# A spare half slot for weights, later copies, other fillers and one wait moved in an encoder trunk on eight cores

## The chip, the cores and the metric

The kernel runs on one Trainium2 chip, on 8 cores, each with its own copy of the program. A core has TensorE (matrix products), VectorE, ScalarE and GpSimd, SyncE (SP), which here only starts DMAs, and 16 DMA engines between the device memory and the on-chip memory (SBUF). Products land in the eight banks of PSUM. The engines run side by side and meet through semaphores. No core talks to another. The metric is the device time in microseconds of the slowest core.

## The reference

What is computed is a stack of two layers on x of 512 tokens by 1024 channels, in float32:

```
for i in range(2):
    x = x + 0.5 * swiglu(rmsnorm(x, g[i, 0]), w_gate, w_up, w_down)   # FFN, width 2816
    u = rmsnorm(x, g[i, 1]) @ w_in[i]                                  # 1024 -> 2048
    y_attn = sliding window attention, 8 heads of 64, window 128 = 2 chunks, a sink per head
    y_conv = silu(layernorm(causal_dwconv31(u_ca * sigmoid(u_cg))))
    y_sc   = u_sb * causal_dwconv3(u_sc * u_sx)
    x = x + (concat(rms(y_attn), rms(y_conv), rms(y_sc)) * g_grp) @ w_out[i]
    x = x + 0.5 * swiglu(rmsnorm(x, g[i, 2]), w_gate, w_up, w_down)    # FFN
out = rmsnorm(x, g_final)
```

with swiglu(h) = (silu(h @ w_gate) * (h @ w_up)) @ w_down. The weights are 165 MB and each core reads them all.

## The kernel before, in words

**Tiling of tokens.** A core returns one chunk of 64 tokens. Since attention and convolutions look back, it also carries the chunks before: 128 tokens in the tile xa (the previous chunk and its own) and, for the first FFN and first mixer alone, 64 more in xb, the halo. The phases (PHASES) are FFN 0, mixer 0, FFN 1, FFN 2, mixer 1, FFN 3. FFN 0 works on the 128 full tokens and the halo (f in STACKED and in FULL), FFN 1 and 2 on 128 tokens, FFN 3 on the last 64 alone.

**The stream of weights.** All weights are one stream of 80 units in the order of use, each of two halves, so halves 0 to 159. A half is 1 MB (128 x 2048 float32) but for the last down unit of an FFN, with half of that. An FFN has 17 units (11 wide ones for gate and up, 6 down ones), a mixer 6 (4 in, 2 out). Halves 0 to 33 belong to FFN 0, 34 to 45 to mixer 0, 46 to 79 to FFN 1, 80 to 113 to FFN 2, 114 to 125 to mixer 1, 126 to 159 to FFN 3. SP issues one DMA per half, in this order (line 479), from one queue; ahead of it it waits until the half that used the slot before has been read (half_free: half_done or unit_done, both given by TensorE).

**Slots.** SBUF has 20 half slots (HALVES). A half needs one for its raw weights. A half of a unit in SPLIT needs a second one for its rounded copy, for which a slot is kept from AHEAD = 4 halves before its use on. home_plan (line 105) hands out slots while the program is built: at each half p the slots of half p - 1 come free, first the copies due are given a slot, then as many raw halves as leave room for all copies. RAW_BEFORE and HI_BEFORE are the halves whose reading a load or a copy must wait for.

**Two ways to multiply.** Units in DIRECT (the first of FFN 0, 1 and 2, both mixers, FFN 3) are multiplied in plain float32; the trace records each such product as two MATMULs. All others are split: ScalarE rounds the raw half to float32r (line 584, high_upto), VectorE subtracts (line 863, low_upto) in place, and TensorE takes three float32r products for each weight tile: high x by high w (line 1262), high x by low w (line 1263), low x by high w (line 1264). The halo in FFN 0 is stacked, high and low parts in one tile xs of 128 columns, two products (lines 1268 and 1269). full_half_as_ready (lines 1289 to 1295) is the same for the first split unit.

**The order of each engine** is written out by hand. In wide unit i of an FFN ScalarE first makes all copies up to the first half of the unit two further on, and only then waits for unit i and does its silu (line 665), then brings the transposed hidden tile of the block before out of PSUM (line 636). VectorE does likewise: low parts first (863), then the product of silu and up (line 947) into h_a, in the halo's case an addition into t_b (line 956) and its product (line 967), then the low part of the hidden tile. TensorE transposes the hidden tile of a block (turn_hidden) behind the first unit of the next block. Ahead of down unit 0 of FFN 0 (down, from line 1422) TensorE waits for sb_ready, the last addition of the halo out of the banks 2 and 3, into which the halo's down products go.

**Between phases** x is transposed in two halves (turn_x, turn_x_half, line 1218), each as soon as VectorE has added its half of the phase's result (x_ready; lines 991 and 1192); VectorE multiplies with the gain out of PSUM (line 874) and TensorE begins the first unit, which is direct (line 1325). v is the stage number: 0, 2, 3, 5 for the FFNs, 1 and 4 for the mixers. keep_busy (line 1226) puts filling products, whose result nobody reads, into an unused bank: 3 ahead of stage 2, 6 ahead of and 3 behind the transposes of stage 5, and 4, 6 (mixer 1 alone) and 3 in the mixers. In FFN 3 the products are at line 1327 (wide) and 1441 (down), and L1621 and L1604 are the mixers' projections.

## Time and profile before

| what | value |
|---|---|
| median of 2 runs | 557.75 us (557.16 to 558.34) |
| the profiled execution, its own time | 558.87 us |
| its span on the slowest core, 5 | 557.0 us |
| spans of the eight cores | 553.1 to 557.0 us |
| TensorE busy | 531.0 us, 95% |
| VectorE, ScalarE, GpSimd busy | 344.9, 271.6, 14.2 us |
| DMA | 165.41 MB, 297 GB/s over the span |

The span goes from the first to the last instruction of a core; the device time has 1.9 us more around it. Busy shares are means over six phases with different limits; the page's 40 slices (13.9 us each) and the table of stretches show which phase has which limit. Matmuls overlap, so a matmul's duration (0.39 us) is longer than the distance from one to the next; the distance is what counts for the time.

### The profile page before, as it was taken

To read this page: it belongs to the slowest core of one execution; us is meant where nothing else is said; L and a number is where in the kernel's file an instruction comes from. 1 tells how busy PE (TensorE), PEld (TensorE's weight loads), DVE (VectorE), ACT (ScalarE), POOL (GpSimd) and SP (SyncE) were. 2 spreads that over 40 slices of the span, in tenths; PEclk is the share of its full clock that TensorE was granted. 3 is DMA by queue.
4 is the path that set the end of the run, shared out by engine and by line. 5 is a ranking of instruction groups with operands and counts; after the bars stand their busy time and mean duration, and the time that the engine had idled before them with its cause. 6 is when DMAs were issued, how large, how long until landed. Compare 5 with 4: busy or idle time off the path is not lost.

```text
span 557.0 us, 6037 instructions; the slowest of 8 cores (553.1 to 557.0 us)
## 1 busy us (share of the span) xinstructions
PE 531.0 (95%) x2353; PEld 357.9 (64%) x2353; DVE 344.9 (62%) x407; ACT 271.6 (49%) x292; POOL 14.2 (3%) x45
## 2 busy tenths in 40 slices
PE   4999999999999998999999999999999999999963
PEld 2588888878885445558888885888888446433320
DVE  1488567665442396369989857999884385531203
ACT  1776646654412226077778738777762226122111
POOL 0000000000000000100000000000000002000000
PEclk9999999999999999999999999999999999999998
DMA  8999999975648997228999999999999999999991
GB/s 253 342 335 333 339 338 327 342 247 189 224 191 249 342 345 271 70 82 264 339 340 342 343 339 331 334 341 346 342 345 338 335 337 342 328 335 341 331 324 43
DMA packets 23965, 165.41 MB, mean 297 GB/s; under 512 B 2688, under 2 KB 2816, under 8 KB 4736
## 3 DMA queue, kind: packets, MB, share of 16 engines
q1 hardware_dynamic: 23776, 164.62, 87.4%
q10 hardware_dynamic: 160, 0.39, 0.3%
q8 instruction: 19, 0.31, 0.2%
q14 instruction: 10, 0.08, 0.1%
HBM read 164.74 MB, written 0.26 MB: 296 GB/s over the span
## 4 chain that ended last, share of the span: by engine, by line
PE 87%; DMA 7%; DVE 3%; SPq 1%; issue 1%; ACT 0%; POOL 0%; DVEq 0%; ACTq 0%; POOLq 0%
PE bank L1262 15%; PE bank L1264 14%; PE bank L1263 14%; PE bank L1325 8%; DMA w_raw<-in_stream 7%; PE bank L1349 6%; PE bank L1269 5%; PE bank L1268 5%; PE bank L1327 5%; PE bank L1218 3%; PE bank L1361 3%; PE bank L1604 2%; PE bank L1621 1%; PE bank L1441 1%; PE bank L1289 1%; PE bank L1292 1%
## 5 line engine op out<-in xcount | busy, mean ns | idle before, releaser
L863 DVE TENSOR_TENSOR w_r<-w_raw,w_r 128x2048 fp32r<-128x2048 f32 (+1 forms) x96 | 211.1, 2222 | 54.6 <-ACT w_r L584 54.3
L584 ACT CAST w_r<-w_raw 128x2048 fp32r<-128x2048 f32 (+1 forms) x96 | 177.7, 1860 | 60.0 <-PE bank L1264 29.4
L1262 PE MATMUL bank<-w_r,xh 128*128 128x512 f32 x216 | 85.2, 394 | 0.0
L1264 PE MATMUL bank<-w_r,xl 128*128 128x512 f32 x216 | 84.2, 390 | 0.0
L1263 PE MATMUL bank<-w_r,xh 128*128 128x512 f32 x216 | 84.2, 390 | 0.0
L1262 PE MATMUL bank<-w_r,acth 128*128 128x512 f32 x132 | 52.8, 400 | 1.1 <-DVE t_b L956 1.1
L1264 PE MATMUL bank<-w_r,actl 128*128 128x512 f32 x132 | 52.1, 395 | 0.0
L1263 PE MATMUL bank<-w_r,acth 128*128 128x512 f32 x132 | 52.1, 395 | 0.0
L956 DVE TENSOR_TENSOR t_b<-bank,t_b 64x512 f32<-64x512 f32 x22 | 15.3, 695 | 51.8 <-ACT t_b L676 51.6
L1264 PEld LDWEIGHTS bank<-w_r,xl 128*128 128x128 f32 x216 | 40.5, 188 | 8.5
L1262 PEld LDWEIGHTS bank<-w_r,xh 128*128 128x128 f32 x216 | 40.6, 188 | 8.4
L1263 PEld LDWEIGHTS bank<-w_r,xh 128*128 128x128 f32 x216 | 40.6, 188 | 8.1
L1325 PE MATMUL bank<-w_raw,junk 128*128 128x512 f32 x96 | 43.4, 598 | 0.5 <-DVE junk L874 0.4
L1327 PE MATMUL bank<-w_raw,xb 128*64 128x512 f32 x176 | 39.6, 596 | 2.2 <-issue 1.2
L676 ACT COPY t_b<-bank 64x512 f32<-64x512 f32 x22 | 12.7, 578 | 48.5 <-PE bank L1327 38.3
L1349 PE MATMUL bank<-w_raw,junk 128*128 128x512 f32 x64 | 32.0, 649 | 2.8 <-DMA w_raw<-in_stream 2.8
L1022 DVE SCALAR_TENSOR_TENSOR conv<-z_t,par,conv 128x128 f32<-128x128 f32 (+1 forms) x120 | 28.1, 309 | 6.1 <-ACT conv L734 6.0
L1269 PE MATMUL bank<-w_r,xs 128*128 128x512 f32 x80 | 31.1, 389 | 0.0
L1268 PE MATMUL bank<-w_r,xs 128*128 128x512 f32 x80 | 31.1, 389 | 0.0
L1325 PEld LDWEIGHTS bank<-w_raw,junk 128*128 128x128 f32 x96 | 17.4, 190 | 20.7 <-issue 20.7
L1262 PEld LDWEIGHTS bank<-w_r,acth 128*128 128x128 f32 x132 | 24.8, 188 | 6.9 <-DVE t_b L956 1.2
L1327 PEld LDWEIGHTS bank<-w_raw,xb 128*64 128x64 f32 x176 | 12.7, 137 | 24.8 <-issue 22.7
(181 smaller groups left out, 558.7 us busy)
## 6 DMA issues: line engine op xcount, KB each, us to landing
w_raw<-in_stream SPq DMA_DIRECT2D x150, 1024.0 KB, 18.5
w_raw<-in_stream SPq DMA_DIRECT2D x12, 512.0 KB, 11.7
xa<-in_x_a SPq DMA_DIRECT2D x1, 512.0 KB, 3.5
xb<-in_x_b SPq DMA_DIRECT2D x1, 256.0 KB, 9.7
gfin<-in_g_final ACTq DMA_DIRECT2D x1, 256.0 KB, 9.5
out<-junk SPq DMA_DIRECT2D x1, 128.0 KB, 2.3
out<-junk ACTq DMA_DIRECT2D x1, 128.0 KB, 2.7
par<-in_par SPq DMA_DIRECT2D x1, 115.5 KB, 3.3
```

The source lines that it names most:

```text
L584: nc.scalar.copy(rounded[hi_home(n, q)][:, e], raw[home(n, q)][:, e]).then_inc(hi_ready, 1)
L863: nc.vector.tensor_tensor(rounded[home(n, q)][:, e], raw[home(n, q)][:, e], rounded[hi_home(n, q)][:, e].bitcast(F32), ALU.subtract).then_ ...
L1022: nc.vector.scalar_tensor_tensor(out=conv[:, c, 0:T], in0=z_t[:, c, o + t:o + t + T], scalar=cols(C_DW + (m * TAPS + t) * CT + c), in1=con ...
L1218: return nc.tensor.transpose(out, src, i)
L1262: nc.tensor.matmul(o, high, wh, start=first, stop=False)
L1263: nc.tensor.matmul(o, high, wl, start=False, stop=False)
L1264: return nc.tensor.matmul(o, lo, wh, start=False, stop=last)
L1268: nc.tensor.matmul(o, both, wh, start=first, stop=False)
L1269: return nc.tensor.matmul(o, both, wl, start=False, stop=last)
L1325: mm = nc.tensor.matmul(out, x_t[:, k, :], w[k], start=k == 0, stop=k == KD - 1)
L1327: mm = nc.tensor.matmul(out[BY_TURNS[k % 2], :], x_t[:, k, :], w[k], start=k < 2, stop=k >= KD - 2)
L1349: mm = nc.tensor.matmul(bank[i % 2][:, :], xg[:, k, :], w[k], start=k == 0, stop=k == KD - 1)
```

## The change

It has five parts. (1) A 21st half slot, SPARE, in memory where the halo tile acts (and a region beside it) lies. It may be used from half 46 (SPARE_FROM) to half 113 (SPARE_UNTIL = 114), FFN 1 and FFN 2. Its first load also waits for x_ready 4, the end of mixer 0. A list of free slots now skips it for halves from 114 on. (2) For the halves 46 to 55 (CLOSE_UNTIL = 56), five units, of which the first is direct, a slot for the copy is kept from 3 halves before the use instead of 4. (3) The fillers are products of 128 x 128 by 512 columns of float32r out of xh instead of 128 x 128 by 128 columns of plain float32 out of par, without a wait, and in stages 2, 3 and 4 two more stand between the transposes of the two halves of x. (4) The wait for sb_ready in down unit 0 of FFN 0 stands behind the products of the full tile for the first half and ahead of those of the halo. The wait for hbl_ready is made only where halo products follow. (5) The tiles in SBUF are laid out anew: xs and its plain view move next to the region of FFN and mixer tiles, the region has 2 x FT tiles instead of 3 x FT less 8, and what doesn't fit (probs, soft) goes to the start of the spare slot.

```diff
+SPARE, SPARE_FROM, SPARE_UNTIL = HALVES, 2 * UF[1], 2 * UM[1]
+CLOSE_UNTIL = 2 * UF[1] + 10
...
-    starts = [max(0, h - AHEAD + 1) for h in copies]
+    starts = [max(0, h - (AHEAD if h >= CLOSE_UNTIL or h < 2 * UF[1] else AHEAD - 1) + 1) for h in copies]
     held = [sum(1 for h, s in zip(copies, starts) if s <= p <= h) for p in range(total)]
+    room = [HALVES + (SPARE_FROM <= p < SPARE_UNTIL) - held[p] for p in range(total)]
     free = [(None, s) for s in range(HALVES)]
+    def take(half):
+        for i, (_, s) in enumerate(free):
+            if s != SPARE or half < SPARE_UNTIL:
+                return free.pop(i)
...
+        if p == SPARE_FROM:
+            free.append((None, SPARE))
         while copied < len(copies) and starts[copied] <= p:
-            hi_before[copies[copied]], hi_home[copies[copied]] = free.pop(0)
+            hi_before[copies[copied]], hi_home[copies[copied]] = take(copies[copied])
             copied += 1
-        limit = min([total] + [later + HALVES - held[later] for later in range(p, total)])
-        while loaded < limit:
-            raw_before[loaded], raw_home[loaded] = free.pop(0)
+        limit = min([total] + [later + room[later] for later in range(p, total)])
+        while loaded < limit and any(s != SPARE or loaded < SPARE_UNTIL for _, s in free):
+            raw_before[loaded], raw_home[loaded] = take(loaded)
+            if raw_home[loaded] == SPARE and raw_before[loaded] is None:
+                raw_before[loaded] = SPARE_FROM - 1
             loaded += 1
...
                         sp.wait_ge(*half_free(*divmod(RAW_BEFORE[2 * n + q], 2)))
+                    if RAW_HOME[2 * n + q] == SPARE:
+                        sp.wait_ge(x_ready, 2 * VM[0] + 2)
...
-            filler = par[:, C_DW - 32:C_DW - 32 + P]
+            filler = xh[:, 4:8, :].rearrange("p k t -> p (k t)")
             def keep_busy(n, b):
-                pe.wait_ge(par_in_s, 16)
                 for _ in range(n):
-                    nc.tensor.matmul(bank[b][:, 0:P], filler, filler, start=True, stop=True)
+                    nc.tensor.matmul(bank[b][:, :], xh[:, 4, :], filler, start=True, stop=True)
...
                     for h in range(2):
+                        if v >= 2 and h == 1:
+                            keep_busy(2, 0)
                         turn_x_half(v, h)
...
                 def down(j, do_halo=True, do_full=True):
-                    if f == 0 and j == 0:
-                        pe.wait_ge(sb_ready, PART_NO[f, WIDE_UNITS - 1] + 1)
...
-                        if stacked:
+                        if stacked and do_halo:
                             pe.wait_ge(hbl_ready, BLOCKS * STACK_NO[f] + j + 1)
...
+                            if f == 0 and (j, q) == (0, 0):
+                                pe.wait_ge(sb_ready, PART_NO[f, WIDE_UNITS - 1] + 1)
                             for k, h in group if stacked and do_halo else ():
```

The rest of the diff is the new layout:

```diff
-        xs = sb("xs", [P, KD, P], F32R)
...
+        junk = sb("junk", [P, D])
+        acts_at = nc.sbuf_base - JUNK_TILES * P * 4
+        REST = (FT - JUNK_TILES) * P * 4
+        rest = sb("rest", [P, REST // 4])
+        spare_at = nc.sbuf_base - REST
+        xs = sb("xs", [P, KD, P], F32R)
...
+        SIZE = 2 * FT * P * 4
+        raw.append(nc.alloc_sbuf_tensor_at(f"w_raw{SPARE}", [P, HALF_UNIT], F32, offset=spare_at))
+        rounded.append(nc.alloc_sbuf_tensor_at(f"w_r{SPARE}", [P, HALF_UNIT], F32R, offset=spare_at))
+        acts = nc.alloc_sbuf_tensor_at("acts", [P, FT, P], F32R, offset=acts_at)
```

## Rows read from the trace of the kernel before

**Rows 1.** The page, busy shares and 40 slices: TensorE, its granted clock, DMA, its rate.

```profile
PE 531.0 (95%) x2353; PEld 357.9 (64%) x2353; DVE 344.9 (62%) x407; ACT 271.6 (49%) x292; POOL 14.2 (3%) x45
...
PEclk9999999999999999999999999999999999999998
DMA  8999999975648997228999999999999999999991
GB/s 253 342 335 333 339 338 327 342 247 189 224 191 249 342 345 271 70 82 264 339 340 342 343 339 331 334 341 346 342 345 338 335 337 342 328 335 341 331 324 43
```

**Rows 2.** The table of cores, a late and an early one.

```profile
core 2: 553.1 us, clock 0.995
...
core 5: 557.0 us, clock 0.997
```

**Rows 3.** Waits of TensorE, line <- what ended them: total, times, longest us.

```profile
PE bank L1441 <- DMA w_raw<-in_stream: 3.6, 5, 1.1
...
PE bank L1327 <- issue: 1.2, 1, 1.2
...
PE bank L1327 <- DMA w_raw<-in_stream: 1.0, 1, 1.0
```

**Rows 4.** Stretches: length, busy us (instructions) by engine, PEclk, DMA share, GB/s.

```profile
241.10:250.30 9.20, 9.20 (x29) 5.10 (x28) 7.06 (x5) 9.20 (x8) 0.73 (x2) 1.00 0.00 1
...
256.00:335.00 79.00, 79.00 (x357) 64.73 (x356) 65.92 (x40) 53.32 (x37) 0.00 (x0) 1.00 1.00 334
335.00:431.00 96.00, 95.62 (x418) 75.57 (x417) 80.84 (x50) 67.34 (x48) 0.73 (x2) 1.00 1.00 339
...
481.00:527.00 46.00, 45.99 (x222) 16.46 (x222) 10.74 (x16) 11.99 (x21) 0.73 (x2) 1.00 1.00 332
527.00:549.00 22.00, 16.06 (x72) 4.74 (x70) 2.73 (x5) 1.72 (x4) 0.00 (x0) 1.00 0.73 253
```

**Rows 5.** Timeline of TensorE, its last matmuls: start, length, line, what, idle before.

```profile
545.22 3.65 PE L1441 MATMUL bank<-w_raw,last_h 128*64 128x512 f32 x16 [0.43 <-DMA w_raw<-in_stream]
```

**Rows 6.** Timeline around the idle DMA: VectorE at mixer 0's end, SP's next load.

```profile
238.44 0.75 DVE L1192 SCALAR_TENSOR_TENSOR xa<-bank,gr,xa 128x512 f32<-128x512 f32 x1 [2.58 <-PE bank L1621]
...
250.26 0.33 SPq L479 DMA_DIRECT2D w_raw<-in_stream  x1
```

**Rows 7.** Timeline at the first down unit of FFN 0.

```profile
119.80 0.69 DVE L956 TENSOR_TENSOR t_b<-bank,t_b 64x512 f32<-64x512 f32 x1
...
120.55 0.51 PE L1262 MATMUL bank<-w_r,acth 128*128 128x512 f32 x1 [1.08 <-DVE t_b L956]
```

**Rows 8.** Timeline of TensorE in the first split unit of FFN 1.

```profile
248.25 1.07 PE L1292 MATMUL bank<-w_r,xl 128*128 128x512 f32 x4
249.16 1.07 PE L1295 MATMUL bank<-w_r,xh 128*128 128x512 f32 x4
```

**Rows 9.** Timeline of TensorE, the six fillers of mixer 1.

```profile
464.13 1.60 PE L1226 MATMUL bank<-par 128*128 128x128 f32 x12
```

**Rows 10.** Timeline of TensorE at the start of stage 3.

```profile
336.07 0.66 PE L1218 MATMUL bank<-ident,xa 128*128 128x128 f32 x4 [0.35 <-DVE xa L991]
336.76 0.67 PE L1325 MATMUL bank<-w_raw,junk 128*128 128x512 f32 x1
```

**Rows 11.** Loads of line 479, issued from 250 to 300 us.

```profile
DMA to landing us min/median/max: 6.0/10.1/12.5
```

**Rows 12.** Timeline of ScalarE, VectorE and TensorE in the first units of FFN 1.

```profile
242.44 5.49 ACT L584 CAST w_r<-w_raw 128x2048 fp32r<-128x2048 f32 x3
...
244.35 11.10 DVE L863 TENSOR_TENSOR w_r<-w_raw,w_r 128x2048 fp32r<-128x2048 f32 x5 [2.14 <-ACT w_r L584]
...
253.06 1.92 ACT L584 CAST w_r<-w_raw 128x2048 fp32r<-128x2048 f32 x1 [0.83 <-PE bank L1295]
255.37 0.74 DVE L947 SCALAR_TENSOR_TENSOR h_a<-bank,rs,h_a 128x512 f32<-128x512 f32 x1
...
258.23 0.60 PE L1218 MATMUL bank<-ident,h_a 128*128 128x128 f32 x4
```

More of the change, by code:

```diff
@@ L239, in at @@
                 size *= n
-            t = nc.alloc_sbuf_tensor_at(name, shape, dt, offset=start + offset[0])
+            if offset[0] + size > SIZE and offset[0] <= SIZE:
+                offset[0] = SIZE + 1
+            place_at = start + offset[0] if offset[0] <= SIZE else spare_at + offset[0] - SIZE - 1
+            t = nc.alloc_sbuf_tensor_at(name, shape, dt, offset=place_at)
             offset[0] += size
-            assert offset[0] <= (END if name == "acts" else SIZE)
+            assert offset[0] <= SIZE + 1 + REST
             return t
@@ L246, in encoder_trunk @@
         actl = at("actl", [P, FT, P], F32R)
-        acts = at("acts", [P, FT, P], F32R)
         offset[0] = FT * P * 4
@@ L299, in stored @@
             return stream[start:start + P * size].rearrange("(p c) -> p c", p=P)
-        landed = [sem(f"landed{s}") for s in range(HALVES)]
+        landed = [sem(f"landed{s}") for s in range(HALVES + 1)]
         quarter_landed = [sem("quarter_landed0"), sem("quarter_landed1")]
@@ L395, in encoder_trunk @@
         RAW_HOME, HI_HOME, RAW_BEFORE, HI_BEFORE = home_plan()
-        loads_into = [0] * HALVES
+        loads_into = [0] * (HALVES + 1)
         LANDED = {}
```

8 lines of the change are left out of this document (3 added, 5 removed).

## The prediction

> **What bounds the kernel now.** I read the page first. TensorE is busy 531.0 of 557.0 us at a granted clock of nine tenths or more in every slice but the last, and the DMA line is at 9 but for the first slice and slices 9 to 19 of 40 [rows 1]. So there are two candidates, and they have to be told apart by stage. The table of cores comes next: the time is that of the slowest core, and core 5 ends 3 to 4 us behind the first one [rows 2]. The waits of TensorE then show how little is left to win on it: 3.6 + 1.0 us for weights in the last FFN, another 1.2 us beside them that the trace calls issue, and one stall of 1.1 us for the halo tile t_b in the first FFN [rows 3, 7].
>
> The stretches show the rest. From 241.1 to 250.3 us the DMA moves 1 GB/s, that is nothing, while TensorE is 9.20 of 9.20 us busy. From 256 us on it stands at a share of 1.00 and 334 to 339 GB/s, through the second and third FFN, and TensorE loses nothing there. In the last stretch, 527 to 549 us, TensorE is busy for only 16.06 of 22 us [rows 4]. The last matmuls end near 548.9 us (the row that starts at 545.22 us and takes 3.65 us), so 22.00 - 16.06 - 0.13 = 5.8 us of it are stalls, and each ends with a landing of weights [rows 4, 5]. That is the reading on which everything hangs: the DMA is the bound from 250 us to the end, hidden until 527 us behind a stock of loaded halves that shrinks because TensorE takes a half in about 2.8 us (12 products, four of which take 249.16 - 248.25 = 0.91 us [rows 8]; transposes between) and the DMA needs 1.0486 MB / 339 GB/s = 3.09 us for one [rows 4]. Any load that goes into the idle stretch before 250 us pulls the whole tail forward, until TensorE itself is the bound there.
>
> Numbers of halves below: unit n has halves 2n and 2n + 1, so 46 to 79 are the second FFN, 80 to 113 the third, 114 to 125 the second mixer, 126 to 159 the last FFN.
>
> **The moved wait.** In unit down 0 of the first FFN TensorE waits for sb_ready before all products. The row shows VectorE's addition into t_b from 119.80 us for 0.69 us and TensorE starting at 120.55 us after 1.08 us of idling [rows 7]. After the change the 12 products of the full tile come first, at 0.2275 us each [rows 8], 2.7 us, and the addition ends long before the halo products. Nothing is queued behind the wait but those. **-1.1 us**, for TensorE and, since the loads are released by TensorE, for all DMAs after it too. The guard on the hbl_ready wait drops a wait that is already satisfied: 0.
>
> **The fillers.** A filler was a plain float32 product of 128 columns, recorded as two instructions: twelve records (six fillers) take 1.60 us [rows 9], 0.26 us each. A new one is a float32r product of 512 columns, 0.23 us by [rows 8]. The nine between the transposes and the first projection of the second mixer lie on TensorE's path (they follow each other without idling): 9 x 0.03 = **-0.3 us**. The others run in time in which TensorE waits for VectorE anyway. Six fillers are new, two between the transposes of the two halves of x at the start of stages 2, 3 and 4. In stage 3 the second four transposes start at 336.07 us after 0.35 us of idling for VectorE, and the first product of weights at 336.76 us [rows 10]. Two fillers take 0.46 us: 0.1 us more than the gap. In stage 4 the pattern repeats, in stage 2 a wait for VectorE behind the transposes takes them in. Bounds: 0 if all fits, 6 x 0.23 = 1.4 us if no gap took any. I take the end near the row, **+0.2 us**. Their other effect would be on the clock. The rows show 1.00 in all five stretches, that of the stage-3 transposes (335 us) and 527 to 549 us with its stalls among them [rows 4]; so there is nothing to win. The Trainium skill (TensorE: Matmul & The Clock Gate, Part 4: PE-mode transpose) says that transposes do not count as activity of the array in the way that products do; by that rule the stretch of transposes and waits would be where the clock falls and fillers would gain something. The trace does not agree: it has 1.00 there, so the sum has 0 for it.
>
> **The spare slot.** I ran the slot plan of both versions. Before, load 64 waits for half 48, 65 for 49, 66 for 50, and so on with 16 halves between. After, load 64 waits for half 44, whose last product lies two plain float32 products (0.9 us) before the end of the first mixer's projection, which released VectorE at 238.4 us [rows 6]; and 65 goes to the spare slot behind half 45 and x_ready 4, which VectorE gives at 238.44 + 0.75 = 239.2 us; 66 to 69 wait for 48 to 51. One slot more and, in five units, one copy fewer in stock make two halves. So two loads of 3.09 us are issued at about 237.5 and 239.3 us instead of 250.26 us [rows 6] and one half later, and run in the 9.2 us of idle DMA; they even end before load 66 is released at 250.3 us. SP's wait for x_ready delays nothing: the next load waits for half 48 anyway. That puts the DMA 2 x 3.09 = **6.2 us** ahead.
>
> Does it stay ahead? From 70 on a load waits for the half 17 before it instead of 16, one half (2.7 us) of the two. It is issued 2.7 us earlier than before while the DMA is 6.2 us earlier, so the time from issue to landing shrinks by 3.5 us. Before, it had a minimum of 6.0 us (the load at 250.26 us, into an empty queue) and a median of 10.1 us in 250 to 300 us [rows 11]. 10.1 - 3.5 = 6.6 us is still over 6.0, so the queue just keeps something to do. Bounds for what is lost to holes there: 0, and one half, 3.1 us (the one that the copies held is given back at half 70). I take 0.5 us. In the last FFN the plans have the same distance of 20 halves. DMA side of the end: -1.1 - 6.2 + 0.5 = **-6.8 us**.
>
> **The copies one half later.** Halves 48 to 55 of the second FFN are rounded by ScalarE (1.92 us) and subtracted by VectorE (11.10 us for five, 2.2 us each), and each rounding now waits for one half more. Only one of them has no room. ScalarE ran three roundings from 242.44 us in one go [rows 12]. After the change half 50 waits for half 47, which ends at 247.5 us (the next unit's second four products start at 248.25 us [rows 8]); 51 runs from 250.3 us (half 48, whose end released the load at 250.26 us), 52 from 253.0 us (unit 24 done, which released the rounding at 253.06 us before [rows 12]) to 254.9 us. VectorE has 52's low part at 257.2 us and then the product into h_a, 0.74 us, until 257.9 us; before, that product started at 255.37 us. TensorE wants it for the transposes at 258.23 us [rows 12]. The low parts of 50 to 55 come 1.0 us or more before their products. Since the rounding of the half two units ahead now also waits for the end of the unit, ScalarE's silu comes up to 1.9 us later there; its reader has a unit of 24 x 0.2275 = 5.5 us. 0 by this replay, with 0.3 us of room at the tightest point; bounds 0 and four units of 1.92 + 2.29 us. I take **+0.2 us**.
>
> **The new layout.** Halo tiles, xs and the mixer's probabilities move in SBUF; no instruction changes its shape. The spare slot is filled only behind the first mixer and is read last by half 111, before the second. 0.
>
> **The end.** With all stalls of the tail gone TensorE is the bound: -1.1 - 0.3 + 0.2 + 0.2 - 5.8 = -6.8 us. The DMA side gives -6.8 us as well, so the two limits fall together, and neither has something to spare. The profiled execution took 558.87 us (557.0 of span, 1.9 around it): 558.87 - 6.8 = **552.1 us**. It was 1.1 us above the median of the runs, 557.75 us; but what varies there is largely the tail that goes, and I keep 552.1 us for the median.
>
> **Rivals.**
> - **The DMA runs dry at half 70.** The second half of the gain is given back, since 70 waits for 53. For it: 6.6 against 6.0 us is little, and the 16 DMA engines do not run level. Against it: the share of 1.00 in 256 to 335 us. Then -1.1 - 3.1 = -4.2 us, 554.7 us, up to 556 with unlucky holes.
> - **The change does not do what it says**: the two loads are issued early, but what they gain does not reach the end (the memory gives less while all eight cores fill their holes at the same moment), or SP is held elsewhere. Only the moved wait counts: 557.7 us. Against it: in the second slice, when all eight cores load, the rate is 342 GB/s [rows 1].
> - **Slower: the roundings are late.** ScalarE now rounds ahead of the silu at each of the units 24 to 27, VectorE's product follows, and TensorE stands at the transposes of the hidden tile. From 1.7 us per unit (6.8 / 4) it takes the whole gain; with 2.0 us, four times, the time is 552.1 + 8 = 560.1 us. For it: VectorE worked without a pause for 11.10 us there [rows 12]. Against it: the replay, and the copies go back to the old distance at half 56.
> - **The clock.** Denser fillers and no stalls on eight cores; each hundredth of mean clock lost on 531.0 us costs 5.3 us, so from 0.013 on the gain is gone, and at 0.02 the time is 562.7 us. The trace speaks against it: with eight cores in dense products core 5 has 1.00 in each stretch and a mean of 0.997 [rows 2, 4]. The Trainium skill (TensorE: Matmul & The Clock Gate, Part 1: The HAM clock gate) states a peak-current limit that lowers a die's clock once three of its cores run dense matmuls; this trace shows the dense load without it.
>
> **How the numbers follow.** Forecast 0.70; dry at half 70, 0.16; only the wait, 0.07; late roundings, 0.05; clock, 0.02. The range takes the forecast and the first rival. Down to 550.3 us: no hole, no late copy, fillers free (-0.9), and a slowest core that starts 0.9 us earlier than core 5 did. Up to 556.0 us. Left out are 0.14 of rivals and 0.04 of the forecast's own tails. Over 2% (what a measurement of this kernel can tell from no change) would be under 546.6 or over 568.9 us: no case reaches the first, the last two only at their far ends. So 0.01 faster, 0.97 within, 0.02 slower.
>
> **What would show each step.** The wait of the first down product on t_b is gone, and the row at 119.8 us moves by nothing but what follows it by 1.1 us. Two DMA issues stand near 236 to 238 us, and the stretch without traffic before 250 us falls from 9.2 to about 3 us. The DMA share stays 1.00 from 256 us on; a lower share between 262 and 300 us is the first rival. ScalarE's roundings in units 24 to 27 wait for the end of a unit; a wait of TensorE's transposes on h_a there is the slower rival. In the tail TensorE's waits for weights fall from 5.8 us to under 1 us. The prediction is wrong if they stay above 2 us, or if they go and the end does not come earlier by as much.

## The result and the profile after

The kernel after the change takes 554.12 us (median of 11 runs, 552.28 to 572.48); the kernel before, run beside it, 559.32 us (10 runs, 557.16 to 592.03). A few executions of both kernels (four of the ten before, one of the eleven after) are some per cent longer, at a lower granted clock on some cores, and the comparison leaves them out. The ratio of the compared runs is **0.9917, 95% interval 0.9901 to 0.9933**: 4.6 us faster, with an interval that leaves out 1, but under the 2% that the forecast set as its mark. The forecast was 552.1 us with a range of 550.3 to 556.0 us; the time lies 2 us above it, beside the 554.7 us of the first rival. The profiled execution took 553.53 us against 558.87 us before, 5.3 us less.

The page of the kernel after, busy shares and slices (rows 1 are those of before), and below it lines of its table of cores.

```profile
PE 531.8 (96%) x2327; PEld 356.6 (65%) x2327; DVE 345.5 (63%) x407; ACT 272.1 (49%) x292; POOL 14.2 (3%) x45
...
PEclk9999999999999999999999999999999999999999
DMA  8999999975667998187999999999999999999992
```

```profile
core 1: 551.6 us, clock 0.998
...
core 4: 549.7 us, clock 0.997
```

TensorE is busy for as long as before, 531.8 against 531.0 us, at the same clock. The cores now end 549.7 to 551.6 us after their start; before it was 553.1 to 557.0 us [rows 2], so the slowest core gained more than the median one. What is gone is idle time at the end. The waits of TensorE, kernel after, in the form of rows 3:

```profile
PE bank L1468 <- DMA w_raw<-in_stream: 1.5, 1, 1.5
PE bank L1379 <- DMA w_raw<-in_stream: 1.5, 1, 1.5
...
PE bank L1292 <- DVE w_r L892: 0.8, 1, 0.8
```

L1468 is the down product of the last FFN (L1441 before): one wait of 1.5 us where there were five of 3.6 us together, with 2.2 us more at its wide units. L1379 stands here for the first product of weights of all, at 8.82 us in FFN 0, which waits for the first load (2.8 us in before, L1349). L1292 waits at 32.59 us, in FFN 0 too. Neither belongs to a step of the change. The stretches of rows 4, kernel after, with the one from 256 us cut in two (length, busy us and instructions of PE, PEld, DVE, ACT, POOL, then PEclk, DMA share, GB/s):

```profile
241.10:250.30 9.20, 9.20 (x29) 5.15 (x28) 6.60 (x5) 7.76 (x7) 0.73 (x2) 1.00 0.59 201
256.00:270.00 14.00, 14.00 (x68) 11.59 (x67) 13.40 (x9) 12.24 (x9) 0.00 (x0) 1.00 0.94 290
270.00:300.00 30.00, 30.00 (x138) 24.80 (x137) 28.57 (x18) 23.64 (x17) 0.00 (x0) 1.00 1.00 327
...
527.00:549.00 22.00, 14.95 (x72) 4.58 (x68) 6.27 (x10) 3.89 (x9) 1.33 (x3) 1.00 0.56 193
```

And the two in the middle, kernel before:

```profile
256.00:270.00 14.00, 14.00 (x68) 11.60 (x66) 13.39 (x9) 10.62 (x8) 0.00 (x0) 1.00 0.99 300
270.00:300.00 30.00, 30.00 (x138) 24.83 (x137) 26.93 (x17) 23.64 (x17) 0.00 (x0) 1.00 1.00 344
```

The stretch ahead of 250.3 us, empty before, is now 0.59 full: the early loads are there. But from 270 to 300 us the DMA moves 327 GB/s where it moved 344, a loss of 17 GB/s x 30 us = 0.51 MB, half a half, while its share still reads 1.00; the share alone would have hidden it. It is so on every core: 323 to 330 GB/s after, 339 to 344 before. The landings of the loads issued from 256 to 300 us say the same (before 9.0, 10.3, 12.5; the 6.0 us of rows 11 belong to the load at 250.26 us alone):

```profile
DMA to landing us min/median/max: 6.8/7.9/10.7
```

A wait list does not show where the time of TensorE went otherwise. I took the start of the same matmul in each kernel, counted from each core's first product of weights, and the median of the eight cores:

| us | before | after | e5 | e6 | e7 | e8 |
|---|---|---|---|---|---|---|
| mixer 0 begins | 164.31 | 164.12 | 163.92 | 161.91 | 161.94 | 164.07 |
| stage 3 begins | 327.68 | 327.43 | 327.24 | 324.60 | 324.57 | 327.35 |
| FFN 3 begins | 472.77 | 472.54 | 472.40 | 469.10 | 468.93 | 472.40 |
| last product | 537.02 | 533.38 | 531.87 | 528.83 | 531.09 | 533.00 |
| FFN 3, start to last product | 64.43 | 60.81 | 59.41 | 59.39 | 61.99 | 60.87 |

Two things stand out. After is only 0.2 us ahead at mixer 0, although the moved wait alone should have given 1.1 us. And FFN 3 takes 60.8 us, 1.4 us over the 59.4 us that it takes in two kernels of the study without stalls. The DMA's own state can be had too: the bytes that the queue of weights has moved at some moment, and the end of the stream if the rest went at 340 GB/s, counted from the first product of mixer 0's output projection (at about 221 us):

| projected end, us, read at | +35 (about 256 us) | +49 | +79 (about 300 us) | +249 |
|---|---|---|---|---|
| before | 318.1 | 319.6 | 319.5 | 319.9 |
| after | 312.0 | 314.0 | 315.3 | 316.1 |
| lead of after | 6.1 | 5.6 | 4.2 | 3.8 |

So the two halves (6.2 us) were won, and 2.0 us of them were gone by about 300 us.

### The profile page after: what moved, and what is told of

The parts are those of the page before. It is cut to its first block, busy times and chain, and to the rows that moved or that the text cites. A ratio compares the mean times of both kernels' runs of the same rounds, so it can differ in the third digit from the quotient of the medians.

```text
span 550.8 us, 5987 instructions; the slowest of 8 cores (549.7 to 551.6 us)
## 1 busy us (share of the span) xinstructions
PE 531.7 (97%) x2327; PEld 356.6 (65%) x2327; DVE 345.4 (63%) x407; ACT 271.6 (49%) x292; POOL 14.2 (3%) x45
## 4 chain that ended last, share of the span: by engine, by line
PE 84%; DMA 9%; DVE 3%; issue 1%; SPq 1%; ACT 1%; POOL 0%; DVEq 0%; ACTq 0%; POOLq 0%
PE bank L1292 15%; PE bank L1294 15%; PE bank L1293 14%; DMA w_raw<-in_stream 9%; PE bank L1355 8%; PE bank L1298 5%; PE bank L1299 5%; PE bank L1357 5%; PE bank L1379 4%; PE bank L1247 4%; PE bank L1634 2%; PE bank L1391 2%; PE bank L1651 1%; PE bank L1254 1%; PE bank L1468 1%
## 5 line engine op out<-in xcount | busy, mean ns | idle before, releaser
L1292 PE MATMUL bank<-w_r,xh 128*128 128x512 f32 x216 | 85.4, 395 | 0.3 <-DVE w_r L892 0.3
L1292 PE MATMUL bank<-w_r,acth 128*128 128x512 f32 x132 | 52.7, 400 | 0.0
L1292 PEld LDWEIGHTS bank<-w_r,xh 128*128 128x128 f32 x216 | 40.6, 188 | 9.2 <-issue 0.8
L1379 PE MATMUL bank<-w_raw,junk 128*128 128x512 f32 x64 | 31.1, 634 | 1.5 <-DMA w_raw<-in_stream 1.5
L1294 PEld LDWEIGHTS bank<-w_r,actl 128*128 128x128 f32 x132 | 24.9, 188 | 5.8
L1292 PEld LDWEIGHTS bank<-w_r,acth 128*128 128x128 f32 x132 | 24.8, 188 | 5.7
```

Of the source, the lines that this page charges most:

```text
L1292: nc.tensor.matmul(o, high, wh, start=first, stop=False)
L1294: return nc.tensor.matmul(o, lo, wh, start=False, stop=last)
L1379: mm = nc.tensor.matmul(bank[i % 2][:, :], xg[:, k, :], w[k], start=k == 0, stop=k == KD - 1)
```

## The experiments

Theories at this point. **Places**: the new layout puts xs, the halo's stationary tile, where TensorE reads it more slowly. **Holes**: from half 70 on a load waits for the half 17 before it, and most of one half is lost to a queue that runs partly dry. Rivals: the fillers or the clock cost the time; the early loads press on something else; the loss is in the tail alone.

One thing is needed to read the numbers: e1 to e4 and e9 to e12 ran on chips where with either kernel only cores 0 and 1 kept nearly the full granted clock (0.98 to 0.99 in the mean of the profiled executions) and the other six had 0.87 to 0.92. Their medians (e1 597.97, e2 598.72, e3 599.72, e4 598.76 against 598.51 us before; e9 607.63, e10 607.55, e11 606.56, e12 604.9 against 606.43 us) say nothing of the end of the kernels. The table of cores of e1, two cores of the same die:

```profile
core 1: 556.2 us, clock 0.981
core 2: 583.2 us, clock 0.916
```

I read these runs from cores 0 and 1, and only up to 480 us: their granted clock is 1.00 in each stretch of 20 us from 400 to 480 us and in each of 100 us before, and 0.87 to 0.95 behind it. For the end there is a hint and no more, the mean span of these two cores (without one long execution of e1) less that of the kernel before on the same chip: -1.5 and -0.7 us for e1 and e12, -2.1 for e2, -4.7 for e3, -1.0 and -2.7 for e4 and e11, -4.7 and -4.4 for e9 and e10, each uncertain by 0.9 to 1.8 us.

### The moved wait alone: e1 and e12

```diff
                 def down(j, do_halo=True, do_full=True):
-                    if f == 0 and j == 0:
-                        pe.wait_ge(sb_ready, PART_NO[f, WIDE_UNITS - 1] + 1)
...
+                            if f == 0 and (j, q) == (0, 0):
+                                pe.wait_ge(sb_ready, PART_NO[f, WIDE_UNITS - 1] + 1)
                             for k, h in group if stacked and do_halo else ():
```

The second of the two is the same kernel again.

> The kernel before with the moved wait alone; layout, slots, copies and fillers as before. If the new place of xs in SBUF is what took back the wait's gain (in the changed kernel each wide unit of the first FFN takes 0.10 us more, and the stacked products of xs are 0.232 us apart instead of 0.227 us), then here the wide units keep their steps of 10.09 and 9.20 us, the first mixer begins 1.1 us earlier measured from the first product, and the time is 1.1 us (0.2%) shorter. If the wait's gain is lost for another reason (a later wait that takes its place), the mixer begins 0.2 us earlier or less here too, and the time is the same.

> The kernel before with the moved wait alone, for its time on undisturbed cores. In the first run of it the first mixer began 0.5 to 1.5 us earlier, measured from the first product, on the two cores with full clock. Theory: the loads of the tail start when halves 42 and 43 and then 48 are free, so they come 1.1 us earlier too, and the time is 1.1 us less (0.2%). Rival: the loads do not follow TensorE by that much, the tail stalls 1.1 us longer and the time is the same.

Measured: the step from the last wide unit over the wait to the next unit falls from 11.14 to 9.99 us in both, 1.15 us less, as forecast (1.1). Mixer 0 begins at 163.31 and 162.73 us on cores 0 and 1 (e12: 163.21 and 163.79), before at 163.85 and 164.20. The wide units of FFN 0 take 9.99 and 9.20 us alternately, as before. TensorE's timeline on core 0 of e1 shows the full tile's products going out without a wait:

```profile
118.71 0.46 PE L1218 MATMUL bank<-ident,t_b 64*128 64x64 f32 x4
119.10 0.50 PE L1262 MATMUL bank<-w_r,acth 128*128 128x512 f32 x1
```

The shifts at mixer 0, 0.4 to 1.5 us, scatter with the first loads; the step does not. So the wait is worth its 1.15 us, and what took it back in the kernel after is something else. What it does to the end of the kernel stays open.

### Places of the tiles: e2, e3, e7

e2 is the kernel before with nine small tiles declared behind gr instead of ahead of h_a, which moves all later tiles down by their size (acth by 1664 bytes, from 195328 to 193664 of a partition, while xs stays; nothing else differs). e3 and e7 do the same to the kernel after; e7 is e3 on a chip where all eight cores had the full clock.

```diff
-        par = sb("par", [P, N_PAR])
-        ident = sb("ident", [P, P])
-        ones = sb("ones", [P, 1])
-        sums = sb("sums", [P, 2])
-        means = sb("means", [P, 2])
-        power = sb("power", [P, 2])
-        rs = sb("rs", [P, 2, 2])
-        rs_squared = sb("rs_squared", [P, 2])
-        rs_score = sb("rs_score", [P, 1])
         h_a = sb("h_a", [P, 2, WIDE])
...
         gr = sb("gr", [P, 3])
+        par = sb("par", [P, N_PAR])
...
```

> The kernel before with the small tiles (par, ident, ones, sums and the like, 373 numbers per partition) moved behind the large ones, so that h_a, t_b, acth, actl, acts and junk start at multiples of 64 bytes; before they started 20 bytes (mod 64) off. Theory place: a float32r product whose stationary tile starts off such a boundary takes 6 to 7 ns more. Then the down units' 396 products of acth and actl and 88 of acts come 0.227 us apart instead of 0.233 us: the down units of the second FFN take 5.46 instead of 5.60 us, TensorE's path gets shorter by about 0.9 us in each of the first three FFNs and 0.6 us more in the first; since the loads bound the end, the time falls by the part before 250 us, 1.5 us, or up to 3 us. Rival: the 0.10 us per wide unit come from something else in the changed layout (a neighbour in use at the same time); then the down units keep 5.60 us and the time is the same.

> The changed kernel with the same small tiles moved behind the large ones, so that xs and all hidden tiles start at multiples of 64 bytes. Theory place: the wide units of the first FFN go back from 10.19 and 9.31 to 10.09 and 9.20 us, the down units from 5.60 to 5.46 us, the first mixer begins 2.4 us earlier than in the changed kernel, and the time is 2 to 2.5 us under that of the changed kernel, 4.1 us less on TensorE's path. Rival: no step changes and the time is that of the changed kernel.

> The changed kernel with the places alone, a second time, for its time: the cores with full clock of the first run had the first mixer 2.4 us earlier and down units of 5.44 instead of 5.58 us. Theory: 2 to 2.5 us (0.4%) under the changed kernel, 1.2% under the kernel before, bound by the loads. Rival (the end follows TensorE): 4 us under the changed kernel.

Measured: in e2 the down units of FFN 1, whose stationary tile is acth, fall from 5.60 to 5.44 us; the wide units of FFN 0, with xs where it was, keep 9.99 and 9.20 us. In e3 the wide units of FFN 0 fall from the 10.09 and 9.31 us of after to 9.99 and 9.20, and the down units from 5.58 to 5.44. Mixer 0 begins at 162.09 and 161.99 us on cores 0 and 1, in after on the same cores of its chip at 164.92 and 164.45. e2 reaches stage 4 at 421.53 and 421.28 us, before at 423.58 and 423.98. With all cores at the full clock e7 reaches mixer 0 at 161.94 us and FFN 3 at 468.93 us, 3.6 us ahead of after. Its time is 551.7 us (551.2 to 551.88), ratio **0.9872 [0.9852, 0.9892]**: 2.5 us of the 3.6 arrive and not all, since the loads are now what is late: FFN 3 takes 61.99 us, 2.6 us of it stalls.

The expectations of e2, e3 and e6 speak of places by multiples of 64 bytes; that was wrong. Every place in question is a multiple of 32, most of 64. What the better places share is in the section on e9 and e10.

The products with xs, grouped by line and tile, 33 to 108 us (count | busy us, mean ns of one | idle before). Kernel before:

```profile
L1269 PE MATMUL bank<-w_r,xs 128*128 128x512 f32 x61 | 23.7, 389 | 0.0
L1268 PE MATMUL bank<-w_r,xs 128*128 128x512 f32 x61 | 23.7, 389 | 0.0
```

Kernel after:

```profile
L1298 PE MATMUL bank<-w_r,xs 128*128 128x512 f32 x60 | 23.7, 396 | 0.0
L1299 PE MATMUL bank<-w_r,xs 128*128 128x512 f32 x60 | 23.7, 394 | 0.0
```

e6 (below), which has e3's places:

```profile
L1299 PE MATMUL bank<-w_r,xs 128*128 128x512 f32 x62 | 24.1, 389 | 0.0
L1298 PE MATMUL bank<-w_r,xs 128*128 128x512 f32 x62 | 24.1, 389 | 0.0
```

389 against 394 to 396 ns is a small mark, but it is on each product, nothing waits, and the counts in the same window (61, 60, 62) go the same way. The products with xh in the same units, whose tile did not move, keep their 390 ns (before, then after):

```profile
L1263 PE MATMUL bank<-w_r,xh 128*128 128x512 f32 x64 | 24.9, 390 | 0.0
```

```profile
L1293 PE MATMUL bank<-w_r,xh 128*128 128x512 f32 x63 | 24.6, 390 | 0.0
```

So the loss goes with the tile and not with the stretch of time. From start to start a product with xs takes 0.227 against 0.232 us.

### The spare slot alone: e4 and e11

The kernel after with copies at the old distance throughout.

```diff
-    starts = [max(0, h - (AHEAD if h >= CLOSE_UNTIL or h < 2 * UF[1] else AHEAD - 1) + 1) for h in copies]
+    starts = [max(0, h - AHEAD + 1) for h in copies]
```

> The changed kernel with copies kept from 4 halves before their use everywhere, as before; the spare slot alone. The stock grows by one half instead of two at the start of the second FFN. If the end follows the loads, the 3.1 us of one half are missing before 256 us, but the holes behind it are smaller, since from half 70 on the plan is the same as in the changed kernel: by the bytes moved at 300 us it then stands 0 to 1 us behind the changed kernel, and the end comes 0 to 1 us later. If instead the holes are not the cause of the 2 us that the changed kernel lost between 256 and 300 us (a slower memory), the end comes 3 us later. If TensorE bounds the end, it comes at the same time.

> The changed kernel with all copies kept from 4 halves before their use, so the spare slot alone, for its time on undisturbed cores. The cores with full clock of the first run had 0.4 to 0.8 us less of loads done than the changed kernel at 300 us, and 3.1 us less at 256 us. Theory: the time is 0.5 us over that of the changed kernel, 0.7 to 0.8% under the kernel before. Rival (the closer copies are worth their half): 3 us over the changed kernel, 0.3% under the kernel before.

Measured on cores 0 and 1: the projected end of the stream read at +35 us is 315.0 (e4) and 315.2 us (e11) against 318.1 before: 3.1 and 2.9 us, one half. At +79 us it is 316.8 and 317.2, a lead of 2.7 and 2.3 us; at +249 us 318.1 in e4, about 2, and 319.8 in e11, whose chip also had the kernel of e12 behind there (322.8). e4 is thus 1.5 us behind after at +79 us, where 0 to 1 us was expected. The idle stretch is less full, 0.24 on core 0 of e4 and 0.44 on that of e11, against 0.59. Core 0 of e4:

```profile
241.10:250.30 9.20, 9.20 (x31) 5.63 (x30) 7.05 (x5) 9.20 (x8) 0.73 (x2) 1.00 0.24 99
256.00:270.00 14.00, 14.00 (x67) 11.61 (x66) 13.71 (x8) 10.60 (x10) 0.00 (x0) 1.00 0.97 300
```

So the spare slot is worth one half and keeps most of it up to 300 us. The closer copies give the second, and it is this second one that is lost: 6.1 less 3.1 is 3.0 us at +35, 4.2 less 2.7 is 1.5 us at +79. Each was expected to end 0 to 1 us behind after; at full clock that was not measured. By the account under "The sum" below, a lead of 2 us at +249 us would be a gain of about 2 us at the end, against the 3.6 us of after; that is an estimate.

### Closer copies through both FFNs: e5

If the loss comes from half 70 waiting for half 53, because the copies' slot is given back at half 56, then it goes when the copies stay close to the end of FFN 2.

```diff
-CLOSE_UNTIL = 2 * UF[1] + 10
+CLOSE_UNTIL = 2 * UM[1]
```

> The changed kernel with the copies kept from 3 halves before their use through the whole second and third FFN (CLOSE_UNTIL = 114) instead of in five units. Theory holes: the closer copies gained 3.1 us of transfer before 256 us and lost most of it until 300 us because from half 70 on each load waits for one half later again (spare slot alone: 3.0 us ahead of the kernel before at 256 us and 2.6 us at 300 us; changed kernel: 6 us and 3.5 to 4 us). Here loads 70 and on wait for the half 18 before them, the lead of 6 us stays through 300 us, and the end comes 1.5 to 2 us earlier than in the changed kernel, as long as TensorE doesn't wait for the copies. Rival: the memory, not the waits, slowed the loads there; then the bytes moved at 300 us are those of the changed kernel and the time is the same. Second rival: the roundings one half later make TensorE wait in both FFNs; then its waits for w_r or h_a appear and the time is longer.

Measured: 553.1 us (551.9 to 592.89, 4 runs), ratio **0.9898 [0.9867, 0.993]**. The projected end at +35, +49, +79 and +249 us is 311.9, 313.3, 313.2 and 314.5: the lead stays at 6.2 to 6.3 us up to 300 us and is 5.4 us at the end, against 4.2 and 3.8 in after. Two rows and the landings of its loads from 256 to 300 us (core 7) show it, 342 GB/s for 327 (338 to 346 over the eight cores), and 10.1 us from issue to landing for 7.9:

```profile
256.00:270.00 14.00, 14.00 (x67) 11.55 (x66) 12.97 (x9) 10.57 (x8) 0.00 (x0) 1.00 1.00 301
270.00:300.00 30.00, 30.00 (x139) 24.81 (x138) 27.35 (x16) 23.67 (x17) 0.00 (x0) 1.00 1.01 342
```

```profile
DMA to landing us min/median/max: 8.6/10.1/11.5
```

FFN 3 now takes 59.41 us, without a wait for weights on the slowest core, and the last product comes 1.5 us before after's. The holes are shown as the cause of the 1.4 us of stalls that after still has. The intervals of e5 and after overlap (their medians differ by 1 us), so it is the milestones that carry this, not the two times. It also says what copies one half later cost TensorE over 28 more split units: nothing, it is at FFN 3 at 472.40 us, after at 472.54.

### Both: e6

e5's line and e3's places in one kernel.

```diff
-CLOSE_UNTIL = 2 * UF[1] + 10
+CLOSE_UNTIL = 2 * UM[1]
...
-        par = sb("par", [P, N_PAR])
...
         h_a = sb("h_a", [P, 2, WIDE])
...
         gr = sb("gr", [P, 3])
+        par = sb("par", [P, N_PAR])
...
```

> The last one with the small tiles moved behind the large ones (places at multiples of 64 bytes) as well. Both gains add if the loads bound the end: the loads start 2.4 us earlier relative to the first product (TensorE is that much earlier at the first mixer) and keep 2 us more of their lead, so the end comes 4 us before that of the changed kernel, 1.6% under the kernel before. If TensorE is the bound by then, it has 4.1 us less work from the places, and the end comes at most 4 us earlier as well. Under 1 us of gain would speak against both.

Measured: **550.62 us** (548.75 to 572.58, 5 runs), ratio **0.9843 [0.9814, 0.9871]**, faster by less than 2%, with an interval below that of after (which begins at 0.9901), the best kernel of the study. The profiled execution took 549.09 us, the cores 545.6 to 546.3. Its page and the only wait for weights that it has in FFN 3:

```profile
PE 528.6 (97%) x2327; PEld 356.2 (65%) x2327; DVE 346.3 (63%) x407; ACT 272.1 (50%) x292; POOL 14.2 (3%) x45
```

```profile
PE bank L1468 <- DMA w_raw<-in_stream: 0.2, 1, 0.2
```

TensorE is busy for 3.2 us less than in after with the same 2327 instructions. That is the price of the places: over the eight cores it is 531.2 to 532.3 us in after and 530.7 to 532.3 in e5, which have the same places, and 527.8 to 529.1 in e7 and 527.6 to 528.6 in e6. The last product comes 4.55 us before after's: 3.4 us are there at the start of FFN 3, and FFN 3 itself is 1.4 us shorter (medians over cores, so they do not add up to the tenth). FFN 3 takes 59.39 us, so the end is now TensorE's (one core of the eight still has a stall of 1 us). The two causes add up: after less places (e7) 2.3 us, after less holes (e5) 1.5 us, both 4.55 us in the last product, more than the 3.8 of the sum, since with the places alone the loads become the limit.

### The old fillers: e8

The kernel after with keep_busy as before the change, and none between the transposes.

```diff
-            filler = xh[:, 4:8, :].rearrange("p k t -> p (k t)")
+            filler = par[:, C_DW - 32:C_DW - 32 + P]
...
+                pe.wait_ge(par_in_s, 16)
                 for _ in range(n):
-                    nc.tensor.matmul(bank[b][:, :], xh[:, 4, :], filler, start=True, stop=True)
+                    nc.tensor.matmul(bank[b][:, 0:P], filler, filler, start=True, stop=True)
...
-                        if v >= 2 and h == 1:
-                            keep_busy(2, 0)
```

> The changed kernel with the fillers of before (plain float32, 128 columns, out of par) and without the two between the transposes. Theory: the new ones gave 0.3 us in the second mixer and cost 0.0 to 0.2 us at the starts of stages 2 to 4, and the end follows the loads; so the time is the same within 0.3 us, and from the start of stage 5 to the end TensorE works as before. Rival: the new fillers keep TensorE's clock up; then the granted clock falls here around 220, 335, 431 or 470 us, and the time is longer.

Measured: 553.94 us (553.4 to 554.53, 4 runs), ratio 0.9913 [0.9892, 0.9935], the same as after's 0.9917; the milestones differ by 0.1 us up to FFN 3 and by 0.4 us in the last product, where its cores scatter by 3.6 us. The clock of its cores is 0.995 to 0.997 as in after. The fillers are worth nothing that can be measured, in time or in clock. In after six of them stand ahead of the transposes of the attention's probabilities:

```profile
463.95 1.65 PE L1254 MATMUL bank<-xh 128*128 128x512 f32 x6
465.54 0.46 PE L1247 MATMUL bank<-ident,probs 64*128 64x64 f32 x4
```

From start to start 1.59 us, 0.265 us each. In e8, 1.54 us for six of the old kind (463.30 to 464.84 us), 0.257 us each. A filler with 512 columns stands at 0.265 us, not at the 0.2275 us that I took from the split products.

### Small shifts of the places: e9 and e10

Both start from e6. e9 declares ones, sums, means and power ahead of h_a again, which moves the tiles behind them by 128 bytes (four tiles that take 32 bytes each); e10 puts a pad of 32 bytes there.

```diff
         xl = sb("xl", [P, KD, P], F32R)
+        sb("pad", [P, 8])
         h_a = sb("h_a", [P, 2, WIDE])
```

> The kernel with the long closer copies and the small tiles behind (e6), but four of the small tiles (128 bytes per partition together) put back ahead of h_a, so that all places behind them move by 128 bytes. The compiled program's addresses correct the earlier wording: every tile was at a multiple of 64 bytes all along; the fast xs lay at byte 181376 and 200832, the slow one at 202496; the fast acth at 204928, the slow one at 195328 and 206592. Fast ones are 128 over a multiple of 256, like all the weight slots and xh, slow ones are multiples of 256. If that is the rule, here (xs 200960, acth 205056, multiples of 256) wide units of the first FFN take 10.09 and 9.31 us again and down units of the second FFN 5.58 us. If the slow place is one of 768 over a multiple of 1024 instead, the steps stay at 9.99 and 9.20 us, and 5.44 us.

> The same with 32 bytes of padding ahead of h_a: xs at 200864, acth at 204960, 160 over a multiple of 256. If what counts is that the stationary tile lies as the weight slots do, modulo 256 or less, it is slow or in between (above 5.44 us for a down unit of the second FFN); if only multiples of 256 are slow, it is fast, 5.44 us.

Measured, with the places of the two tiles in bytes of a partition and the unit times of FFN 0 (wide) and FFN 1 (down):

| kernel | xs at | wide units, us | acth at | down units, us |
|---|---|---|---|---|
| before | 181376 | 9.99 / 9.20 | 195328 | 5.60 |
| after | 202496 | 10.09 / 9.31 | 206592 | 5.58 |
| e3, e6, e7 | 200832 | 9.99 / 9.20 | 204928 | 5.44 |
| e9 | 200960 | 10.09 / 9.31 | 205056 | 5.58 |
| e10 | 200864 | 10.11 / 9.30 | 204960 | 5.60 |

The products with xs on core 0 of e9 take longer again, in the same columns as above:

```profile
L1298 PE MATMUL bank<-w_r,xs 128*128 128x512 f32 x60 | 23.7, 396 | 0.0
L1299 PE MATMUL bank<-w_r,xs 128*128 128x512 f32 x60 | 23.7, 394 | 0.0
```

A shift by 128 and one by 32 bytes both bring back the whole loss. The places with the shorter units all lie 128 bytes over a multiple of 1024 (acth of e2 too, at 193664), the others 768, 256 and 160 over one. The slots of the weights, the other operand of these products, begin 128 over a multiple of 1024 as well, at 1152 + 8192 k, and xh (173184) too. Whether the place itself counts or its distance to the weights, and by which step, is not settled: the weights were moved in no run.

## Why the prediction was right or wrong

**What bounds the kernel: right.** The tail waits for loads, and loads brought forward into the idle stretch move it. FFN 3 became 3.6 us shorter in the median of the cores (64.43 to 60.81 us) while TensorE's busy time hardly changed (531.0 to 531.8 us).

**The moved wait: right, by itself.** 1.15 us for 1.1. The first down product starts at 120.44 us in after, ahead of the addition that it used to wait for (first TensorE's row, then VectorE's, kernel after):

```profile
120.44 0.50 PE L1292 MATMUL bank<-w_r,acth 128*128 128x512 f32 x1
...
120.85 0.69 DVE L985 TENSOR_TENSOR t_b<-bank,t_b 64x512 f32<-64x512 f32 x1
```

**The new layout, "0": wrong.** This step failed first. It was costed at nothing with the words that no instruction changes its shape; but xs moved from 181376 to 202496, and each of its products takes 5 to 7 ns longer. Nine split wide units of FFN 0 at 0.10 us each are 0.93 us (the first of the ten is left out, its length varies with the first loads from 9.2 to 11.2 us). With the wait: -1.15 + 0.93 = -0.22 us. Measured from the second split unit to the first down product, medians of the eight cores: 88.01 us before, 87.80 us after, -0.21 us. At mixer 0 the medians give 164.12 - 164.31 = -0.19 us, where single cores scatter by up to 1.8 us. e3, e7, e9 and e10 show it by taking it away and bringing it back. The same places cost the kernel before too, at acth (down units at 5.60 for 5.44 us), which is why e6 beats both.

**The spare slot, first part: right.** Two halves, 6.2 us, ahead at 256 us: measured 6.1. SP issues its two loads from 236.60 us on (kernel after):

```profile
236.60 2.90 SPq L508 DMA_DIRECT2D w_raw<-in_stream  x2
```

The empty 9.20 us became (1 - 0.59) x 9.20 = 3.8 us, about the 3 us forecast.

**The holes, +0.5 us: the right mechanism, mis-sized.** The prediction compared a time from issue to landing of 6.6 us with a minimum of 6.0 us and found that the queue "just keeps something to do". Measured were 6.8 to 10.7 us with a median of 7.9, and still 2.0 us were lost between 256 and 300 us. It took for the mark the 6.0 us of the one load into an empty queue, while under a full queue no load of before landed in less than 9.0 us (256 to 300 us). The rate fell well above 6.0 us: at a median of 7.9 us it is 327, at 10.1 us 342 GB/s (after and e5, slowest cores). This is the first rival's mechanism, with two thirds of its price of 3.1 us, and e5 shows it by taking it away. Another 0.4 us went later, up to the last FFN. The first rival had the DMA share between 262 and 300 us as its mark; it hardly moved (0.94 in 256 to 270 us, then 1.00), and the rate was the better one.

**The copies one half later, +0.2 us: the replay's 0 is right, the 0.2 us on top of it was not there.** The replay gave VectorE's low part of half 52 until 257.2 us, the product into h_a until 257.9, TensorE's transposes at 258.23. Kernel after, VectorE and then TensorE:

```profile
257.15 0.75 DVE L976 SCALAR_TENSOR_TENSOR h_a<-bank,rs,h_a 128x512 f32<-128x512 f32 x1
...
258.19 0.60 PE L1247 MATMUL bank<-ident,h_a 128*128 128x128 f32 x4
```

No wait stands at the transposes. ScalarE's roundings wait for the ends of units, as forecast (kernel after):

```profile
247.51 1.91 ACT L613 CAST w_r<-w_raw 128x2048 fp32r<-128x2048 f32 x1 [1.14 <-PE bank L1355]
250.55 1.92 ACT L613 CAST w_r<-w_raw 128x2048 fp32r<-128x2048 f32 x1 [0.55 <-PE bank L1325]
```

The one wait for a low part that TensorE has, 0.8 us (the line L1292 <- DVE above), is in FFN 0, where no copy was moved, and stands there at 0.5 to 1.2 us on five cores of the kernel before as well. The slower rival (late roundings) is out: e5 keeps the copies close in all units and costs nothing.

**The fillers, -0.3 and +0.2 us: wrong in the first, too small to matter.** Nine at 0.265 instead of 0.257 us are +0.07 us, not -0.3. I took the distance of one kind of product for another. The six new ones fit into the gaps: in stage 4 they stand at 431.67 us and the transposes follow at 432.26 us. e8 gives 0 for all of it.

**The tail, -5.8 us: mis-sized, then not all won.** Against the 59.4 us of e5 and e6, FFN 3 took 66.45 us on core 5 of before: 7.05 us of stalls, not 5.8, since the modelled ends of the matmuls cover the first part of each wait. TensorE's side was thus not -6.8 us with nothing to spare, and the loads alone set the end. In after 1.4 us of stalls stay in the median of the cores; the row of the longest, kernel after:

```profile
536.36 1.94 PE L1468 MATMUL bank<-w_raw,last_h 128*64 128x512 f32 x8
539.80 3.65 PE L1468 MATMUL bank<-w_raw,last_h 128*64 128x512 f32 x16 [1.50 <-DMA w_raw<-in_stream]
```

The starts lie 3.44 us apart. A record takes (3.65 - 1.94) / 8 = 0.214 us, the first row's eight 1.71 us, so the wait is 1.7 us where the row says 1.50. It was forecast under 1 us; it missed that, and stayed under the 2 us that were to count as wrong.

**The sum.** One account holds all kernels to within 0.6 us. Take the shift of mixer 0's start and of the lead for the loads, the shift of FFN 3's start for TensorE, both against before, whose median core has 64.43 - 59.40 = 5.0 us of stalls; what is left of them should be 5.0 + (loads) - (TensorE), and not under 0. The measured stalls are FFN 3 less 59.4 us, a floor taken from e5 and e6 themselves, so for these two the last column only says that they have the same length:

| us | loads | TensorE at FFN 3 | stalls left, by the sum | measured |
|---|---|---|---|---|
| after | -0.2 - 3.8 = -4.0 | -0.2 | 1.2 | 1.4 |
| e5 | -0.4 - 5.4 = -5.8 | -0.4 | 0 | 0.0 |
| e7 | -2.4 - 3.6 = -6.0 | -3.8 | 2.8 | 2.6 |
| e6 | -2.4 - 5.7 = -8.1 | -3.7 | 0.6 | 0.0 |

The prediction had -6.8 us for the loads: -1.1 (wait) - 6.2 + 0.5. Measured: -0.2 (the wait less the places) - 6.2 + 2.0 + 0.4 = -4.0 us. The median core gained 3.6 us, the profiled execution 5.3 and the compared runs 4.6 us: before, the stalls of the slowest core were 2 us longer than those of the median one, and where the stalls go this difference goes too. What fixes a core's share of it stays open. So the forecast of -6.8 us came within 1.5 us of the profiled -5.3 partly by luck: its loads' side was 2.8 us too good (0.9 for the places, 1.9 for the holes), and 1.7 us of that (5.3 less 3.6) came back through the slowest core's longer stalls, which no term of the sum had. The time lies in the range because the range took in the first rival.

**The other rivals.** "Only the wait" is out by the lead. The clock: the granted clock is 0.995 to 0.998 on all cores of after. The Trainium skill (TensorE: Matmul & The Clock Gate, Part 1: The HAM clock gate) states a peak-current limit that comes into force once three cores of a die run dense matmuls. The profile here does not show it with all eight cores dense. On the two other chips something of the kind was there, with both kernels alike, but not for the whole die: in e1 cores 0 and 1 have 0.98 and cores 2 and 3 of the same die 0.91 to 0.92. It does not bear on the difference of the kernels.

**Left open:** the closer copies without the spare slot were not tried; the end time of the wait alone and of the spare slot alone was not had at full clock; which rule the places follow; and the 0.4 us of lead that after loses between 300 us and the last FFN.

## What to carry to other kernels

When a stream of loads is the bound, cost one more buffer by what each later load waits for, all the way to the end: two halves won at a gap are kept only if the distance between a load and its releaser does not shrink again later, and the rate falls well before the queue is empty. When a change moves operand tiles in memory, compare the distance from product to product of each tile before and after, since a tile can get slower with no wait anywhere. Read stalls from start to start of the products, and the price of an instruction from rows of its own kind.

## What the runs showed of the hardware

- **The place of the stationary tile.** A 128x128 by 512 column float32r product with xs takes 0.227 us from start to start at one place and 0.232 us at another 32 or 128 bytes off; acth, judged by its units of 5.44 and 5.60 us, behaves alike. From after to e6 that is 3.2 us of TensorE's busy time (531.8 to 528.6 us), with the same instructions.
- **The rate falls before the queue is empty.** With a median of 7.9 us from issue to landing (1 MB each) the core's rate is 327 GB/s, with 10.1 us 342 GB/s, at a share of 1.00 in both. Over the eight cores it is 323 to 330 GB/s at medians of 7.5 to 8.9 us (after) and 338 to 346 GB/s at 8.9 to 10.1 us (e5), so the median alone does not fix the rate.
- **Chips differ.** The kernel before had a mean granted clock of 0.992 or more on all cores of some chips in most executions, and 0.87 to 0.93 on six of eight cores of two others, where cores 0 and 1 of die 0 had 0.98 to 0.99.
